# Half of the first expert pair's gate weights in a place of its own, the second pair's loaded where it lay

### What is the reference?

```python
def _moe(h, router_w, router_b, w_gate, w_up, w_down):
    tok = h.reshape(B * T, D)
    ...
    act = jax.nn.silu(jnp.einsum('nd,edf->nef', tok, w_gate)) * jnp.einsum('nd,edf->nef', tok, w_up)
    out = jnp.einsum('nef,efd->nd', act * gates[..., None].astype(act.dtype), w_down)
    return out.reshape(B, T, D).astype(h.dtype)
```

### Which lines change?

The ring of weights and the array behind it become one allocation, the arena, so that one address expression with a register can reach both. For u = 0, the gate chunks of the first pair (j = 0 and 1, 1024 KB each) are loaded to places of their own in that second part; the place of j = 0 overlaps the third tile of htok, so its load stands behind the wait for the rows that are written out from there. The same two parts of the second pair are loaded into their regular places before the first turn begins. VectorE works out for every turn which address TensorE is to read, in four more operations; TensorE reads the two addresses at the head of each turn.

```diff
--- before.py
+++ after.py
@@ -138,7 +138,8 @@
         x = sb("x", T * D)
         xt_gla = sb("xt_gla", KC * TOK + 2 * T * W5)
         xt, gla_in = xt_gla[:, 0:KC * TOK], xt_gla[:, KC * TOK:]
-        ring = sb("ring", RING * CHUNK_W)
+        arena = sb("arena", RING * CHUNK_W + 13312)
+        ring, shared = arena[:, 0:RING * CHUNK_W], arena[:, RING * CHUNK_W:]
         gate = sb("gate", 2 * D)
         modt = sb("modt", DEPTH * 96)
         bcol = sb("bcol", DEPTH * 48)
@@ -159,7 +160,6 @@
 
         qkvp = sb("qkvp", 12 * 390)
         otok = sb("otok", T * W5)
-        shared = sb("shared", 13312)
         late = shared[:, 0:4608]
         proj = shared[:, 4608:10752]
         tail = shared[:, 10752:13312]
@@ -227,7 +227,7 @@
         token_rows = [nc.dram_tensor(f"token_rows{l}", [TOK, D], F32).ap() for l in range(DEPTH)]
         xg, ag, hact, ht = late[:, 0:1024], late[:, 1024:1536], late[:, 1536:2048], late[:, 2048:2560]
         oe, hott = late[:, 2560:3584], late[:, 3584:3968]
-        jobs = ctx.enter_context(nc.sbuf_tensor("jobs", [1, 4 * TURNS + E // 2 + 1 + DEPTH], mybir.dt.int32))
+        jobs = ctx.enter_context(nc.sbuf_tensor("jobs", [1, 6 * TURNS + E // 2 + 1 + DEPTH], mybir.dt.int32))
 
         def col(at, n):
             return small[:, at:at + n]
@@ -379,6 +379,17 @@
                 return ring[:, at:at + half]
             return ((xt_gla[:, 2 * half:3 * half], s_gla[:, :]), (qkvp[:, 1536:1536 + half], xt_gla[:, 0:half]),
                     (xt_gla[:, half:2 * half], proj[:, 0:half]))[j - RING][u]
+
+        HOME_AT = 4 * TURNS + E // 2 + 1 + DEPTH
+        FIRST_HOME = RING * CHUNK_W + 4608 + CHUNK_W // 2
+
+        def gate_home(l, j):
+
+            return (dense_end[l] + j) % RING * CHUNK_W
+
+        def first_home(j):
+
+            return FIRST_HOME + j * CHUNK_W // 2
 
         def made(eng, name, n, k=0):
 
@@ -1032,7 +1043,7 @@
                             mm = pe.transpose(banks[b][:, k * P:(k + 1) * P], rows_in[:, at:at + P], c("ident"))
                         mm.then_inc(sem("expert_gather_full"), 1)
 
-                def hidden(q, name, first_chunk):
+                def hidden(q, name, first_chunk, homes=None):
 
                     ps = banks[EXPERT_BANKS[name][0]]
                     for part in range(2):
@@ -1040,7 +1051,10 @@
                         for k in range(4):
                             for u in range(2):
                                 at = (part * 4 + k) * P + u * SLOTS
-                                mm = pe.matmul(ps[u * SLOTS:(u + 1) * SLOTS, :], xg[:, at:at + SLOTS], w[u][:, k, :],
+                                moved = w[u][:, k, :]
+                                if u == 0 and homes is not None:
+                                    moved = arena[:, bass.ds(homes[part] + k * W5, W5)]
+                                mm = pe.matmul(ps[u * SLOTS:(u + 1) * SLOTS, :], xg[:, at:at + SLOTS], moved,
                                                start=(part == k == 0), stop=(part == 1 and k == 3))
                         mm.then_inc(sem("expert_chunk_used") if part == 0 else sem(f"expert_{name}_full"), 1)
 
@@ -1088,7 +1102,7 @@
                 used(pe, "slots", before + l)
                 gather(before)
                 used(pe, "gather", before + l, 1)
-                hidden(before, "gate", 0)
+                hidden(before, "gate", 0, [first_home(j) for j in range(2)])
                 slots(before + 1)
                 hidden(before, "up", 2)
                 used(pe, "slots", before + (l + 1))
@@ -1097,12 +1111,14 @@
                 turns = turns_of(pe, l)
                 with pe.Fori(0, turns) as i:
                     n = i + before
+                    homes = [pe.value_load(jobs[0:1, bass.ds(i + (HOME_AT + j * TURNS + 1), 1)], min_val=gate_home(l, j), max_val=first_home(j))
+                             for j in range(2)]
                     out_empty(pe, n)
                     output(n)
                     used(pe, "gather", n + (l + 1), 1)
                     slots(n + 2)
                     used(pe, "gate", n)
-                    hidden(n + 1, "gate", 0)
+                    hidden(n + 1, "gate", 0, homes)
                     hidden(n + 1, "up", 2)
                     used(pe, "slots", n + (l + 2))
                     gather(n + 2)
@@ -1144,6 +1160,12 @@
                 w = a[("exp_w_gate", "exp_w_up", "exp_w_down")[j // 2]][l, e]
                 src = w.rearrange("(p k) n -> p (k n)", p=P)[:, part * CHUNK_W // 2:(part + 1) * CHUNK_W // 2]
                 sp.dma_start(expert_part(l, j, u), src).then_inc(sem(f"expert_chunk{j}_in"), 16)
+
+            def load_first(l, j, u):
+
+                src = a["exp_w_gate"][l, PAIR_EXPERTS[0][u]].rearrange("(p k) n -> p (k n)", p=P)[:, j * CHUNK_W // 2:(j + 1) * CHUNK_W // 2]
+                at = gate_home(l, j) + CHUNK_W // 2 if u else first_home(j)
+                sp.dma_start(arena[:, at:at + CHUNK_W // 2], src).then_inc(sem("expert_first_in"), 16)
 
             def pair_used(j, q):
 
@@ -1195,17 +1217,25 @@
                 load_part(l, 3, 1, PAIR_EXPERTS[0][1])
                 for j in range(RING):
                     reusable(dense_end[l] - RING + j)
-                    for u in range(2):
-                        load_part(l, j, u, PAIR_EXPERTS[0][u])
+                    if j < 2:
+                        load_first(l, j, 1)
+                    else:
+                        for u in range(2):
+                            load_part(l, j, u, PAIR_EXPERTS[0][u])
                     if j == 0:
                         full(sp, ("branch", l, 2, T - 1, 1))
                         load_part(l, 4, 0, PAIR_EXPERTS[0][0])
+                        sp.wait_ge(sem("branch_normed"), l * 3 + 3)
+                        load_first(l, 1, 0)
                 full(sp, ("modg", l, 1, 1, 1))
                 load_part(l, 3, 0, PAIR_EXPERTS[0][0])
                 full(sp, ("htok", l, T - 1, 1))
                 load_part(l, 4, 1, PAIR_EXPERTS[0][1])
                 load_part(l, 5, 0, PAIR_EXPERTS[0][0])
+                load_part(l, 0, 0, PAIR_EXPERTS[1][0])
+                load_part(l, 1, 0, PAIR_EXPERTS[1][0])
                 sp.wait_ge(sem("rows_out"), 16 * T * (l + 1))
+                load_first(l, 0, 0)
                 load_part(l, 5, 1, PAIR_EXPERTS[0][1])
                 before = before_layer(sp, l)
                 turns = turns_of(sp, l)
@@ -1213,7 +1243,7 @@
                     end = sp.value_load(jobs[0:1, LAST_AT + pair - 1:LAST_AT + pair], min_val=pair - 1, max_val=PAIRS_MAX - 2)
                     for j in range(6):
                         pair_used(j, end + before)
-                        for u in range(2):
+                        for u in range(1 if pair == 1 and j < 2 else 0, 2):
                             load_part(l, j, u, PAIR_EXPERTS[pair][u])
                 last = turns + before
                 rows_sent(sp, l, last)
@@ -1406,8 +1436,12 @@
                     pool.sem_inc(sem(f"expert_chunk{j}_ready"), 1)
 
                 rows(before + l)
-                for j in range(4):
-                    ready(j, 1)
+                pool.wait_ge(sem("expert_first_in"), 64 * (l + 1))
+                for j in range(2):
+                    pool.sem_inc(sem(f"expert_chunk{j}_in"), 32)
+                    pool.sem_inc(sem(f"expert_chunk{j}_ready"), 1)
+                ready(2, 1)
+                ready(3, 1)
                 made(pool, "gather", before + l, 1)
                 rows(before + (l + 1))
                 ln_params(1)
@@ -2353,6 +2387,9 @@
                 link(dve.tensor_copy(jobs[0:1, X_AT:X_AT + TURNS], first))
                 link(dve.tensor_scalar(jobs[0:1, X_AT + TURNS:X_AT + 2 * TURNS], first, 2.0, float(E), ALU.add, ALU.min))
                 link(dve.tensor_copy(jobs[0:1, S_AT:S_AT + TURNS], base))
+                for j in range(2):
+                    link(dve.tensor_scalar(first, pair, 0.5, float(first_home(j) - gate_home(l, j)), ALU.is_lt, ALU.mult))
+                    link(dve.tensor_scalar(jobs[0:1, HOME_AT + j * TURNS:HOME_AT + (j + 1) * TURNS], first, float(gate_home(l, j)), None, ALU.add))
                 link(dve.tensor_scalar(jobs[0:1, P_AT:P_AT + TURNS], pair, 1.0, None, ALU.add))
                 link(dve.tensor_scalar(jobs[0:1, LAST_AT:LAST_AT + E // 2], ends, -1.0, None, ALU.add))
                 if l + 1 < DEPTH:
```

### Where does the old version spend its time?

How to read it: one execution, slowest core, us unless ns; L and a number is a source line. 1 busy time by engine, 2 the same in 40 slices (tenths; PEclk the granted TensorE clock), 3 DMA queues, 4 the chain that set the end, 5 groups by cost and what they waited for, 6 DMA issues and landing times.

```text
span 2092.3 us, 20958 instructions
## 1 busy us (share of the span) xinstructions
PE 1860.1 (89%) x7727; PEld 997.5 (48%) x7727; DVE 871.9 (42%) x1865; ACT 426.5 (20%) x799; POOL 222.3 (11%) x237
## 2 busy tenths in 40 slices
PE   6999999999999969879599999999999996978983
PEld 3546666445444434225264666654544444424541
DVE  1527756734365540000563677574533134000006
ACT  1131143133000221111123212413400022111111
POOL 2223321000000000000001333100000000000000
PEclk8999999999999979999899999999999997999996
DMA  9530011353445569989822011126235336998393
GB/s 335 204 124 20 21 56 46 124 178 111 172 166 195 201 224 419 422 370 380 342 67 73 32 41 56 46 95 207 102 121 201 109 145 227 422 421 325 149 420 151
DMA packets 108572, 393.17 MB, mean 188 GB/s; under 512 B 6562, under 2 KB 6946, under 8 KB 83792
## 3 DMA queue, kind: packets, MB, share of 16 engines
q1 hardware_dynamic: 97456, 355.74, 45.0%
q0 software_dynamic: 11040, 36.43, 4.8%
HBM read 369.06 MB, written 23.08 MB: 187 GB/s over the span
## 4 chain that ended last, share of the span: by engine, by line
PE 66%; DMA 15%; DVE 10%; ACT 4%; issue 3%; SPq 1%; POOL 1%; DVEq 0%; POOLq 0%; ACTq 0%
PE bank L469 21%; DMA s_gla<-in_exp_w_up 9%; PE bank L1043 8%; PE bank L640 6%; PE bank L592 6%; PE bank L952 6%; PE bank L1064 3%; DMA ring<-in_exp_w_gate 2%; PE bank L868 2%; PE bank L656 2%; DMA qkvp<-token_rows,row_index 1%; DMA shared<-expert_rows 1%; DMA expert_rows<-shared,row_home 1%; PE bank L890 1%; PE bank L507 1%
## 5 line engine op out<-in xcount | busy, mean ns | idle before, releaser
L469 PE MATMUL bank<-ring,xt_gla 128*128 128x512 f32 x1152 | 499.8, 593 | 2.8 <-ACT xt_gla L1684 1.9
L469 PEld LDWEIGHTS bank<-ring,xt_gla 128*128 128x128 f32 x1152 | 217.4, 190 | 274.1 <-issue 271.6
L1043 PE MATMUL bank<-ring,shared 128*64 128x512 f32 x960 | 219.6, 604 | 18.4 <-POOLq L1406 17.1
L1043 PEld LDWEIGHTS bank<-ring,shared 128*64 128x64 f32 x960 | 105.1, 139 | 114.9 <-issue 42.4
L2320 DVE TENSOR_TENSOR shared<-shared,bank 128x512 f32<-128x512 f32 x20 | 21.1, 1054 | 322.7 <-PE bank L1043 322.7
L1064 PE MATMUL bank<-xt_gla,shared 128*64 128x512 f32 x320 | 141.9, 596 | 0.7 <-POOLq L1406 0.7
L640 PE MATMUL bank<-shared 128*128 128x128 f32 x1024 | 128.2, 281 | 10.1 <-DVE shared L1999 8.9
L640 PEld LDWEIGHTS bank<-shared 128*128 128x128 f32 x1024 | 121.3, 191 | 23.0 <-DVE shared L1999 15.0
L592 PE MATMUL bank<-xt_gla,ring 128*128 128x384 f32 x384 | 124.3, 486 | 2.1 <-DVE xt_gla L1780 2.1
L952 PE MATMUL bank<-ring,qkvp 128*128 128x512 f32 x288 | 125.0, 593 | 0.0
L1834 DVE SCALAR_TENSOR_TENSOR xt_gla<-ring,scol,xt_gla 128x512 f32<-128x512 f32 x168 | 112.3, 746 | 0.0
(11 more groups left out here) (386 smaller groups left out, 2281.4 us busy)
## 6 DMA issues: line engine op xcount, KB each, us to landing
ring<-in_w_in SPq DMA_DIRECT2D x32, 2048.0 KB, 11.4
ring<-in_exp_w_gate SPq DMA_DIRECT2D x64, 1024.0 KB, 15.4
ring<-in_w_mod SPq DMA_DIRECT2D x24, 2048.0 KB, 8.3
ring<-in_exp_w_up SPq DMA_DIRECT2D x32, 1024.0 KB, 18.4
xt_gla<-in_exp_w_down SPq DMA_DIRECT2D x32, 1024.0 KB, 21.9
s_gla<-in_exp_w_up SPq DMA_DIRECT2D x16, 1024.0 KB, 23.2
qkvp<-in_exp_w_down SPq DMA_DIRECT2D x16, 1024.0 KB, 20.1
xt_gla<-in_exp_w_up SPq DMA_DIRECT2D x16, 1024.0 KB, 19.8
```

Of the source, the lines that this page charges most:

```text
L469: mm = pe.matmul(ps[:, 0:width], xtv[:, k, t * P:(t + 1) * P], w_of(k), start=(k == 0), stop=(k == KC - 1))
L1043: mm = pe.matmul(ps[u * SLOTS:(u + 1) * SLOTS, :], xg[:, at:at + SLOTS], w[u][:, k, :], start=(part == k == 0), stop=(part == 1 and k == 3))
```

### How fast was the old version?

| | us |
|---|---|
| measured, median of three (lowest, highest) | 2093.17 (2092.14, 2097.1) |
| the profiled execution's own time | 2094.04 |
| its span in the profile | 2092.3 |
| TensorE busy | 1860.1 |
| VectorE busy | 871.9 |
| ScalarE busy | 426.5 |
| GpSimd busy | 222.3 |
| gate and up products (L1043), busy, the commonest of three groups | 219.6 |

### Faster or slower?

New time over old: 1.0039, so close to no change.

| | us |
|---|---|
| before, median of 20 runs (lowest, highest) | 2092.1 (2086.44, 2101.27) |
| after, median of 20 runs (lowest, highest) | 2100.46 (2092.81, 2112.82) |
| ratio, 95% interval | 1.0039 (1.0024 to 1.0055) |
| after, the profiled execution's own time | 2102.82 |
| after, its span in the profile | 2100.6 |

The change costs 0.39%, about 8 us (0.0039 x 2092.1). The bytes moved are the same, 393.17 MB.

A forecast was written before the change was run, and what follows sets the result against it. Weight transfers were taken to set the pace in the first part of each expert stage. The sum 10 - 2 - 1.5 - 2 us, gathers about even, gave 4 to 5 us gained: 2088.5 us, range 2080 to 2096.

The forecast's parts named there:

- What was moved: Expert stages: 2 x 1024 KB moved ahead of the DMA gap shorten the full stretch 5.0 us a layer, 10 at most.
- The register reads: TensorE's two reads per turn hide where it waits for weights, cost 0.3 us in some six other turns, 2 us in all.
- The gathers "about even": Expert stages: a first gather perhaps longer than 4.72 us and a second shorter than 9.13 us roughly cancel.
- the strongest way to the other side: 2 MB queued ahead of written rows delays first gather and gate products 4 to 5 us a layer: 2100 us; slower 0.10.
- The list of turns: Four VectorE operations delay the list SyncE waits for, and with it the restart of loads, about 1 us a layer.
- The queue running empty: Before a down chunk's place comes free, 2 MB fewer may empty the queue: 0.5 to 2 us a layer, 1.5 in the sum.

### Why was the prediction wrong?

The forecast was 2088.5 us, 4 to 5 us faster; the kernel became 8 us slower, outside the range that ended at 2096.

- **What was moved: the gain was mis-sized.** The forecast said that 2 x 1024 KB leave the stretch in which the DMA engines run full at 422 GB/s, 5.0 us a layer and 10 us at most, and that the later turns keep this lead. The direction was right, the size was not. With the two losses below mended (the reads behind the down products, the early loads issued when the first gather has landed), the full stretch of the first layer ended 3.0 us sooner after the dense part, and the expert stages took 271.4 and 309.0 us for 272.8 and 310.5 before: some 1.5 us a layer. In the timed runs that kernel took 2082.89 us, 0.9966 of the kernel before (0.9942 to 0.9990), 7 us less with an interval of 2 to 12. In the changed kernel TensorE's waits for weights fell from 27.9 to 18.3 us in the first layer and from 19.3 to 13.3 in the second, but that is no mark of the lead: they fell to 22.8 and 12.3 with the reads alone and the loads of before, and stood at 26.9 and 18.9 with the moved loads and the reads out of the way. What held back the rest of the 5.0 us is in part seen (the point on the queue below) and in part open.
- **The register reads: the main cause.** This is the step that failed. The forecast gave them 0.3 us in each of six turns, 2 us in all, and let them hide in the other turns; put alone into the kernel before they cost 8 us. They sit at the head of the turn, after the transposes of the activations and before the wait for ScalarE's copy of them, where TensorE has nothing queued. The profile shows 0.95 us of "issue" between the copy and the down products, where the kernel before has 0.04, so two reads take some 0.9 us beyond what the wait for the copy covers; the idle time ahead of the down products rose from 13.8 to 30.2 us over 20 turns. There are not six such turns but twelve on the chain: 0.9 x 12 = 11 us. The longer pause costs a second time: behind it the granted clock sometimes falls to 0.50, and in three turns of the second layer the down products took 8.75 us for 7.06, 5 us. (The first turn of the first layer was as slow, but such a first turn is also slow, 9.23 us, in a kernel with the reads late, so it isn't put down to them.) Part of this is taken back where the transfers set the pace: the first expert stage, bound by them for longer, grew by only 3.2 us (276.0 for 272.8), and part of that is the gathers' (next point), while the second grew by 7.8 (318.3 for 310.5); with the reads alone it was 1.3 and 8.9 us. The reads and the addressing put alone into the kernel before took 2100.01 us, ratio 1.0041 (1.0019 to 1.0062), the whole measured loss; with the reads behind the down products they took 2091.81 us, ratio 1.0005. In the changed kernel that one move brought 2091.32 us, ratio 0.9989 for 1.0039, and taking the registers out brought 2093.84 us.
- **The gathers "about even": the second failed step.** The forecast saw the longer first gather and the shorter second one and set them against each other. It left out of the sum what it had named as the strongest way to the other side. The two early loads are issued just before the token rows are written out; in the changed kernel that write takes 10.92 us and comes onto the chain, the first gather takes 7.85 us for 4.72, and the first gate products begin 4.3 us later in one layer and 4.5 us in the other. The Trainium skill (DMA: Bandwidth & Descriptors, Issuing engines are not separate DMA queues) says that transfers started by different engines run on the same 16 DMA engines and interleave. The trace agrees with it by these durations: here GpSimd's small urgent transfers met SyncE's 1024 KB loads. The second gather gave back 2.8 us. The restart of the loads hung on the same delay: the second pair's other chunks are issued when the first gate products have used theirs, so the restart moved back from 45.0 to 49.0 us after the dense part, and 4.0 us of the 5.0 us lead were gone. With the early loads issued only when the first gather had landed, and the reads left at the head, the kernel took 2093.31 us, ratio 0.9994 (0.9975 to 1.0013). That this delay cancelled the lead shows in the kernel with the early loads and no register reads: 1.0005 (0.9985 to 1.0024), its expert stages 273.0 and 310.4 us for 272.8 and 310.5.
- **The list of turns.** The forecast took off 1 us a layer because VectorE's four more operations delay the list that SyncE waits for. SyncE had the list 0.7 us later after the dense part (37.1 us, 752.8 - 715.73, for 36.4, 758.8 - 722.43), but nothing hung on it: the next loads were issued only 8.6 us behind it in the kernel before (767.44) and 11.9 us after (764.71), when the first gate products had used a chunk. (SyncE's wait for it is shorter, 4.6 us for 7.1, since SyncE comes to it later, behind the written rows.) In the kernel before with only these operations and late reads nothing was lost (1.0005). The term should have been about 0, and the forecast's reading that the DMA engines stand still because SyncE waits 7.1 us for the list holds only for the first part of the gap.
- **The queue running empty.** The forecast took off 1.5 us because, with 2 MB fewer in front, the queue might run empty just before a down chunk comes free. It didn't run empty there, but with both losses mended the DMA engines moved 340 GB/s for 411 in 10 us after the restart, about 1.7 us of transfer in the first layer (an estimate from these two rates). So the term was of the right size a layer, 0.5 to 2 us; the sum took 1.5 us for both layers together.
- **The strongest way to the other side.** It was named right, down to the time (2100 us for 2100.46 measured), but the weights were the wrong way round: it put 4 to 5 us a layer on the queue and left the reads as an addition. By the runs the reads alone are worth the loss, and the queue ate the gain. That the sum of the two came out so near 2100 us is luck in part. The slower side was given a chance of 0.10.

What is settled less well is the size of the queue's part once the reads are out of the way: with the reads late, moving the loads took the kernel from 0.9989 (0.9969 to 1.0008) to 0.9966 (0.9942 to 0.9990), and these intervals overlap; the expert stages say 3.6 us for both layers (273.2 and 310.8 us to 271.4 and 309.0), one execution of each. With the reads at the head, the same move took it from 1.0039 (1.0024 to 1.0055) to 0.9994 (0.9975 to 1.0013), and they don't. The two mends bring 0.0050 and 0.0045 alone and 0.0073 together, so they share some slack.

### What carries over to other kernels?

A register that an engine reads from memory costs time on that engine's own queue. Read it behind work that is already queued, never at the head of a turn between one engine's result and the products that wait for it: the same two reads cost 8 us at the head and nothing one step later. Look for it as "issue" in the chain, since the list of waits puts this time down to the engine that was waited for.

A wait that shrinks is no proof of a gain. Here the waits for weights shrank by a third, mostly because TensorE came late to them. Compare the length of the stage, and look whether the wait also shrinks with the other part of the change alone.

An early load isn't free because the DMA engines are idle a little later. Put it into the gap itself, behind the small transfers that the next products hang on; a megabyte ahead of them delays exactly what the head start was to serve.

### What did the runs show of the hardware?

- Two register reads on TensorE took about 0.9 us beyond the wait that they overlap (0.95 us of "issue" for 0.04). Each is 0.30 us in the trace, and the second begins 0.8 us after the first. Read while down products were queued, they left 0.04 us.
- A stretch of 3.5 us with twelve transposes (1.75 us) and 1.8 us of idle time was followed by the lower clock in some turns (8.75 us) and not in others (7.06 us) that look alike in the chain; what tells them apart wasn't found. With the pause 0.9 us shorter, none of 35 turns on the chains beyond the first of a layer was slow; some first turns were (9.23 and 9.27 us).
- With 2 x 1024 KB more in flight, the write of three times 512 KB came onto the chain with 10.92 us; from issue to landing its transfers took 8.9 us for 7.6 (medians, first layer).
- An indirect gather stretched from 4.72 to 7.85 us with these two loads and one more of 1024 KB (a gate part of the first pair) issued ahead of it or beside it. With that one alone it took 6.79 us, and 6.00 in another run.
